# First feed-forward projection by seven block products, tokens in three passes

### What does this kernel compute?

```python
D_MODEL, SEQ, DEC_BATCH, DEC_SEQ, D_FF, CONV_W = 1024, 2048, 8, 4, 2816, 3   # all float32
# layer: x is the prompt (2048 tokens) and 8 sample sequences of 4 tokens, 2080 in all
m = token_mixers(rmsnorm(x, norm_mix_pre), ...)      # ends in merged @ w_out
x = x + rmsnorm(m, norm_mix_post)
f = conv_ffn(rmsnorm(x, norm_ffn_pre), ...)
x = x + rmsnorm(f, norm_ffn_post)

def rmsnorm(x, w):
    return x * lax.rsqrt(jnp.mean(x * x, axis=-1, keepdims=True) + 1e-6) * w

def conv_ffn(h, conv_buf, w_ffn_in, conv_w, conv_b, w_ffn_out):
    u, g = _split(h @ w_ffn_in, (D_FF, D_FF))        # 1024 -> 2 x 2816
    up = jnp.concatenate([conv_buf, u], axis=1)
    c = conv_b
    for j in range(CONV_W):
        c = c + conv_w[j] * up[:, j:j + L]
    y = (jax.nn.gelu(c, approximate=True) * g) @ w_ffn_out
    return y, up[:, L:]
```

### What does the change do?

Two neighbouring weight tiles (u and g of one j) and two neighbouring blocks of tokens form a 2x2 block product over the halves of the 1024 features; it is computed by seven products in place of eight. The tokens go in three passes of 2 x 348, 2 x 346 and 2 x 346 columns, so that there are 3 x 22 = 66 iterations of 7 products of 4 x 3 matmuls. Weights are loaded anew in each pass. Four of the seven weight operands are sums or differences and are made by GpSimd; four of the seven token operands likewise, by GpSimd, once per pass. VectorE adds the products together out of four banks. The norm's squares and sums are taken in the w_out stage, block by block; the scaling of a pass is VectorE's. Weight buffers are now allocated by stage, so that a stage no longer loads the next one's first weights. The diff, cut to its core:

```diff
+PASSES = ((0, 348), (696, 346), (1388, 346))
+class Pairs:
+    SUMMED = (1, 3, 2, 5)
+    BANK = (0, 3, 1, 2, 0, 2, 3)
+    LOADED = (1, 0, 5, 4)
+    TURNED = (3, 1, 2, 6)
+    POOL_LOW = (2, 4, 6)
+    def sum_weights(self, pool, n, pair, slot):
+        raw, s = self.w_raw[slot], self.w_sum
+        a11, a12, a21, a22 = raw[:, 0, 0:4], raw[:, 0, 4:8], raw[:, 1, 0:4], raw[:, 1, 4:8]
+        self.loaded(pool, pair, slot)
+        for i, (x, y, op) in enumerate(((a11, a21, ALU.subtract), (a21, a22, ALU.add), (a22, s[:, 0], ALU.subtract),
+                                        (a12, s[:, 2], ALU.subtract))):
...
+            self.nc.gpsimd.tensor_tensor(s[:, i], x, y, op).then_inc(self.summed.sem, 1)
+    def split_hi(self, act, n, pair, slot, q):
...
+        if (due := self.product.count(7 * (n - 1) + (q + 1))) is not None:
+            act.wait_ge(self.product.sem, due)
+        self.nc.scalar.activation(self.w_hi[:, q], self.weights(slot, q), ACT.Copy).then_inc(self.w_hi_ready.sem, 1)
+    def split_lo(self, dve, n, slot, q):
+        dve.wait_ge(self.w_hi_ready.sem, self.w_hi_ready.count(7 * n + (q + 1)))
+        self.nc.vector.tensor_tensor(self.w_lo[:, q], self.weights(slot, q), self.w_hi[:, q].bitcast(F32), ALU.subtract
+                                     ).then_inc(self.w_lo_ready.sem, 1)
+    def turn(self, pool, p, step):
...
+        out, a, b = ((3, 1, 0), (1, 5, 1), (2, 5, 3), (6, 4, 2))[step]
+        self.nc.gpsimd.tensor_tensor(x[out], x[a], x[b], ALU.subtract).then_inc(self.x_turned.sem, 1)
+    def x_high(self, act, p, q):
...
+        if (due := self.product.count(7 * (self.count * p - 1) + (q + 1))) is not None:
+            act.wait_ge(self.product.sem, due)
+        self.nc.scalar.activation(self.x_hi[:, q, :, :width], self.x_raw[:, q, :, :width], ACT.Copy).then_inc(self.x_hi_ready.sem, 1)
+    def multiply(self, pe, p, n, q):
+        width = PASSES[p][1]
+        out = self.pg.bank[self.BANK[q]][:, :width]
+        pe.wait_ge(self.w_lo_ready.sem, self.w_lo_ready.count(7 * n + (q + 1)))
+        for k in range(4):
+            w_hi, w_lo, x_hi, x_lo = self.w_hi[:, q, k], self.w_lo[:, q, k], self.x_hi[:, q, k, :width], self.x_lo[:, q, k, :width]
+            pe.matmul(out, w_hi, x_hi, start=k == 0 and q < 4, stop=False, skip_group_check=True)
+            pe.matmul(out, w_lo, x_hi, start=False, stop=False, skip_group_check=True)
+            last = pe.matmul(out, w_hi, x_lo, start=False, stop=k == 3, skip_group_check=True)
+        last.then_inc(self.product.sem, 1)
...
 def project_out_phase(...)   # w_out stage, with ahead=pairs
+            def square_x(b):     # ScalarE, at unit 4 of the next block
+                    last = nc.scalar.activation(yn[:, columns], x[:, columns], ACT.Square)
+            def moments(b):      # GpSimd
+                g.tensor_tensor(yn[:, 0:4], yn[:, 0:4], yn[:, 4:8], ALU.add).then_inc(S["moment_added"].sem, 1)
+                g.tensor_tensor(yn[:, 0:2], yn[:, 0:2], yn[:, 2:4], ALU.add).then_inc(S["moment_added"].sem, 1)
+                g.tensor_tensor(moment[:], yn[:, 0], yn[:, 1], ALU.add).then_inc(S["moment_added"].sem, 1)
+            def sums_x(b):       # TensorE, then root_x on ScalarE and invert_x on VectorE
+                nc.tensor.matmul(SUMS[:, :TB], ones[:], moment[:], start=True, stop=True).then_inc(S["x_sums_full"].sem, 1)
...
 def ffn_in_phase(pg, pairs):
+        A, D_, B, C = (pg.bank[i] for i in (0, 3, 1, 2))
+        # VectorE, one iteration n (previous = iteration n - 1)
+                    convolve(*previous(p, n, pair, slot, j))
+                    low(0)
+                    gate(*previous(p, n, pair, slot, j))
+                    low(1)
+                    sum_u2(p, n)         # u2 = p1 + B, after product 3
+                    low(2)
+                    sum_v_c22(p, n)      # v = u2 + C after product 4; g's second half = v + D_
+                    if isinstance(j, int) and 16 <= j < 20 and p < LAST_PASS:
+                        pairs.scale(dve, p + 1, j - 16)
+                    low(3)
+                    low(4)
+                    sum_c12(p, n)        # u's second half = u2 + C, after product 6
+                    low(5)
+                    sum_c21(p, n)        # g's first half = u2 + D_, after product 7
+                    low(6)
+        # TensorE
+            free = {0: "c11_read", 1: "c21_done", 2: "u2_done", 3: "c12_done"}
+            taken = {4: "p1_copied", 5: "v_done", 6: "c22_done"}
+                    for q in range(7):
+                        if q in free and (due := S[free[q]].count(n)) is not None:
+                            pe.wait_ge(S[free[q]].sem, due)
+                        if q in taken:
+                            pe.wait_ge(S[taken[q]].sem, S[taken[q]].count(n + 1))
+                        if isinstance(j, int) and j == 0:
+                            pairs.x_ready(pe, p, q)
+                        pairs.multiply(pe, p, n, q)
```

More of the change, by code:

```diff
@@ L1533, in load_residual @@
                     sp.wait_ge(S["y_stored"].sem, due)
+                if ahead is not None and (due := S["x_squared"].count(b)) is not None:
+                    sp.wait_ge(S["x_squared"].sem, due)
                 sp.dma_start(x[:], residual[:, :, tokens(b)].rearrange("k p t -> p k t")).then_inc(S["residual_in"].sem, 16)
@@ L1542, in body @@
                 for un in range(U):
-                    if tail and un == KK and ahead is not None:
+                    if tail and un == 0 and ahead is not None:
                         sp.wait_ge(S["y_stored"].sem, S["y_stored"].count(2 * 32))
-                        ahead.sync(sp, 0)
+                        ahead.load_norm(sp)
+                        ahead.load_x(sp, 0)
+                        for n in range(2):
+                            ahead.load(sp, n, n // 2, n % 2, n)
                     if first(b) and un + 2 < KK:
@@ L1604, in root, with root_x @@
                 nc.scalar.activation(rstd[:], SUMS[:, :TB], ACT.Sqrt, bias=eps[:], scale=1.0 / D).then_inc(S["y_rooted"].sem, 1)
+            def square_x(b):
+                for half in range(2):
+                    act.wait_ge(S["y_added"].sem, S["y_added"].count(b * 2 + (half + 1)))
+                    columns = slice(4 * half, 4 * half + 4)
+                    last = nc.scalar.activation(yn[:, columns], x[:, columns], ACT.Square)
+                last.then_inc(S["x_squared"].sem, 1)
+            def root_x(b):
+                act.wait_ge(S["x_sums_full"].sem, S["x_sums_full"].count(b + 1))
+                nc.scalar.activation(ahead.rstd[:, tokens(b)], SUMS[:, :TB], ACT.Sqrt, bias=eps[:], scale=1.0 / D
+                                     ).then_inc(S["x_rooted"].sem, 1)
             def body(b, tail):
@@ L1609, in body @@
                         root(b - 1)
+                    if ahead is not None and not first(b):
+                        if un == NORM_AT + 3:
+                            square_x(b - 1)
+                        elif un == U - 1:
+                            root_x(b - 1)
                     if first(b) and un + 2 < KK:
@@ L1650, in norm @@
                 dve.wait_ge(S["y_inverted"].sem, S["y_inverted"].count(b + 1))
+                if ahead is not None and (due := S["moment_added"].count(b * 3)) is not None:
+                    dve.wait_ge(S["moment_added"].sem, due)
                 for n in range(4 * half, 4 * half + 4):
@@ L1658, in add, with invert_x, norm_step @@
                 v.tensor_tensor(x[:, columns], x[:, columns], yn[:, columns], ALU.add).then_inc(S["y_added"].sem, 1)
-            norm_steps = (invert, lambda b: norm(b, 0), lambda b: norm(b, 1), lambda b: add(b, 0), lambda b: add(b, 1))
+            def invert_x(b):
+                dve.wait_ge(S["x_rooted"].sem, S["x_rooted"].count(b + 1))
+                v.reciprocal(ahead.rstd[:, tokens(b)], ahead.rstd[:, tokens(b)]).then_inc(ahead.rstd_ready.sem, 1)
+            def norm_step(b, step):
+                if step == 0:
+                    invert(b)
+                elif ahead is None:
+                    (norm if step < 3 else add)(b, (step - 1) % 2)
+                elif step < 3:
+                    for half in range(2):
+                        (norm if step == 1 else add)(b, half)
             def body(b, tail):
@@ L1665, in body @@
                     if 0 <= un - NORM_AT < 5 and not first(b):
-                        norm_steps[un - NORM_AT](b - 1)
+                        norm_step(b - 1, un - NORM_AT)
+                    if ahead is not None and tail and 2 <= un < 6:
+                        ahead.scale(dve, 0, un - 2)
+                    if ahead is not None and un == U - 1 and not first(b):
+                        invert_x(b - 1)
                     if first(b) and un + 2 < KK:
@@ L1686, in _ @@
                 add(NB - 1, half)
+            if ahead is not None:
+                invert_x(NB - 1)
         @block.gpsimd
@@ L1702, in body @@
```

(128 more changed lines are left out.)

390 lines of the change are left out of this document (257 added, 133 removed).

### What does the profiler show before the change?

One profiled execution on the slowest core, in us unless ns is written; L12 is line 12 of the kernel. 1 busy time (PEld: TensorE's weight loads), 2 busy tenths in 40 slices (PEclk: granted clock), 3 DMA queues, 4 the chain that ended last, 5 costly groups with the idle time before them and its releaser, 6 DMA issues. The chain is left out here.

```text
span 3172.5 us, 42035 instructions
## 1 busy us (share of the span) xinstructions
PE 2961.5 (93%) x15950; PEld 2839.4 (89%) x15950; DVE 1265.0 (40%) x1738; ACT 932.6 (29%) x1669; POOL 338.6 (11%) x349
## 2 busy tenths in 40 slices
PE   4899998999999959989769999999999998999997
PEld 3899997888888859989659999999999998999997
DVE  6200003666666643246682222222222223544453
ACT  4211112444444432245441111111111112443432
POOL 5100001111111012212250000000000000110100
PEclk8999999999999969999879999999999999999998
DMA  3121212333322264545621101110111014543442
GB/s 137 55 73 68 72 68 88 94 89 94 90 87 87 80 218 157 169 153 195 220 81 54 53 27 53 53 47 33 53 53 45 35 53 148 185 152 123 142 146 82
DMA packets 202416, 310.44 MB, mean 98 GB/s; under 512 B 20512, under 2 KB 175712, under 8 KB 199520
## 3 DMA queue, kind: packets, MB, share of 16 engines
q1 hardware_dynamic: 202352, 309.61, 29.3%
HBM read 213.36 MB, written 97.34 MB: 98 GB/s over the span
## 5 line engine op out<-in xcount | busy, mean ns | idle before, releaser
L130 PE MATMUL bank<-h_hi_ffn,w_hi_sb 128*128 128x416 f32 x1760 | 624.4, 355 | 21.3 <-POOL h_lo_ffn L246 17.3
L131 PE MATMUL bank<-h_hi_ffn,w_lo_sb 128*128 128x416 f32 x1760 | 623.2, 354 | 0.0
L132 PE MATMUL bank<-h_lo_ffn,w_hi_sb 128*128 128x416 f32 x1760 | 621.2, 353 | 0.0
L130 PE MATMUL bank<-h_hi_sb,w_hi_sb 128*128 128x416 f32 x1400 | 512.5, 366 | 16.1 <-POOL h_lo_sb L246 15.5
L132 PE MATMUL bank<-h_lo_sb,w_hi_sb 128*128 128x416 f32 x1400 | 494.7, 353 | 0.0
L131 PE MATMUL bank<-h_hi_sb,w_lo_sb 128*128 128x416 f32 x1400 | 493.2, 352 | 0.0
L130 PEld LDWEIGHTS bank<-h_hi_ffn,w_hi_sb 128*128 128x128 f32 x1760 | 336.7, 191 | 27.3 <-issue 24.8
L132 PEld LDWEIGHTS bank<-h_lo_ffn,w_hi_sb 128*128 128x128 f32 x1760 | 333.6, 190 | 4.7
L131 PEld LDWEIGHTS bank<-h_hi_ffn,w_lo_sb 128*128 128x128 f32 x1760 | 333.0, 189 | 0.8
L130 PE MATMUL bank<-src_hi_out,w_hi_sb 128*128 128x416 f32 x880 | 310.7, 353 | 13.3 <-DVE src_lo_out L1643 12.6
L132 PE MATMUL bank<-src_lo_out,w_hi_sb 128*128 128x416 f32 x880 | 311.3, 354 | 0.0
(11 more groups left out here) (274 smaller groups left out, 3938.1 us busy)
## 6 DMA issues: line engine op xcount, KB each, us to landing
z<-z_stage_sb SPq DMA_DIRECT2D x175, 208.0 KB, 1.9
w_raw_sb<-w_ffn_out SPq DMA_DIRECT2D x60, 512.0 KB, 3.5
src_raw_out<-act SPq DMA_DIRECT2D x55, 416.0 KB, 4.2
w_raw_sb<-w_ffn_in SPq DMA_DIRECT2D x44, 512.0 KB, 5.1
act<-x_ffn SPq DMA_DIRECT2D x22, 1024.0 KB, 4.1
w_raw_sb<-w_in SPq DMA_DIRECT2D x35, 512.0 KB, 3.9
gates_mrg<-z SPq DMA_DIRECT2D x80, 208.0 KB, 2.5
w_raw_sb<-w_out SPq DMA_DIRECT2D x25, 512.0 KB, 3.5
```

The lines of the kernel that those rows point to most:

```text
L130: pe.matmul(out, w_hi, x_hi, start=first, stop=False)
L131: pe.matmul(out, w_lo, x_hi, start=False, stop=False)
L132: return pe.matmul(out, w_hi, x_lo, start=False, stop=last)
```

### How long did it take before?

| what | value |
|---|---|
| time, median of 3 | 3175.97 us |
| span of the profiled execution | 3172.5 us (its own time is among the three above, which the page does not tell apart) |
| TensorE matmul busy | 2961.5 us, 93% of the span |
| TensorE weight loads busy | 2839.4 us, 89% |
| VectorE, ScalarE, GpSimd busy | 1265.0, 932.6, 338.6 us |
| mean granted TensorE clock | 0.967 of full speed |
| first and last matmul on w_out's source (`src_hi_mix`) | 1370.7 and 1559.7 us |
| first and last matmul on the ffn norm's output (`h_hi_ffn`) | 1601.9 and 2634.0 us |
| first matmul on the second projection's source (`src_hi_out`) | 2647.3 us |
| ScalarE split of 128x1024 weights, of 128x832 of h | 1072 ns, 895 ns |
| GpSimd copy of 128x16 | 1028 ns |

### What was expected?

TensorE was taken to bound the ffn stage. Savings of 106 + 34 less costs of 10, 18, 8 and 10 made 94 us less, about 3082; 3083 us was predicted, range 3055 to 3125.

### Faster or slower?

Run time went up by 0.98%.

The changed kernel takes 3205.76 us (median of 4, 3204.24 to 3208.55) against 3174.8 us before in the same runs: ratio 1.0098, 95% interval 1.0084 to 1.0113. It is slower by 31 us; 3083 was forecast. The profiled execution has a span of 3202.7 us.

What follows compares the result with a forecast made beforehand.

Steps and rivals of the forecast that it cites:

- Fewer columns per matmul: ffn stage: 5544 matmuls of 346 to 348 columns, about 161 ns each, take 892 us, 106 less than before.
- The strongest rival: ffn stage: fp32r weight loads under long matmuls need 189 ns, 1048 us plus stalls, about 3230 in all; chance of slower 0.06.
- 10 us of small stalls: ffn stage: VectorE slows beside busy GpSimd, and sum v has only 1.4 us of slack before the sixth product; costs 10 us.
- 18 us for the two pass changes: ffn stage: GpSimd's turned token operands hold up ScalarE and with it the sums, 8 to 10 us per pass change.
- First iteration 8: Start of the ffn stage: the first iteration costs 8 us.
- the norm's 34 us: ffn stage: some 34 us of norm and slow clock besides the matmuls fall away.
- The gap before the ffn stage hardly changes: Gap ahead of ffn: squares, GpSimd's adds (7 us) and reciprocal stay serial, block 0's scaling and splitting goes; about 40 us stays.
- Stage starts and tail: Weights no longer loaded ahead cost 3 us at two stage starts, the longer tail 4; the sum takes 10.
- The rival in which the sums merely arrive late: ffn stage, posed for the experiments: late GpSimd sums cost through dependence; unused sums would give 3165 to 3185 us; no chance given.

### Why was the prediction wrong?

The main cause of the measured 31 us loss: the change gives GpSimd long tensor_tensor work (264 operand sums in the ffn stage, token operands, norm sums in the w_out stage), and VectorE's instructions with two SBUF operands stand still while it runs. That makes VectorE the bound of the projection and eats its gain. With the width of GpSimd's weight sums cut to 2 columns, and all of VectorE's work left, the kernel took 3129.4 us; with the same sums at full width, computed but unused, it took 3203.5. With the later passes' token operands and the norm's first two adds cut as well, and one queue of loads reordered, it took 3079.0. A second cause stands in the w_out stage: the norm's sums that were moved there cost 37 us, and GpSimd's long adds are only a part of that.

The time forecast, 3083 us, and the one measured, 3205.8, are 123 us apart. Some 86 of them lie between the first and the last matmul of the ffn stage (928 us by the forecast's terms, 1014 measured), and 40 in the w_out stage, for which the sum had no term.

- **Fewer columns per matmul.** Forecast: 5544 matmuls of about 161 ns, 892 us. Right in rate: with the weight sums cut TensorE was saturated, and 1257 matmuls took 200 us, 159 ns each. The strongest rival, weight loads that bind at 189 ns, is refuted by the same number: loads show 0.19 us each, yet start every 0.16 us. The gain was there, and was lost again to waits.
- **"10 us of small stalls" on VectorE in the ffn stage.** This is the step that failed. VectorE's own work was well added up: about 10 us per iteration were forecast, and it was 10.5 of 13.37 with the weight sums cut (157.4 us busy in 200). What was mis-sized is the collision with GpSimd. A row of the kernel before had shown a VectorE multiply at a mean of 1057 ns beside a busy GpSimd against 646 elsewhere, and that was taken as a mild stretching of a few instructions. It is no stretching: an instruction waits until GpSimd's ends, 0.69 us becoming up to 3.68. In the steady stretch the mean split is 1.10 us in place of 0.69. For seven splits that is 2.9 us an iteration, part of it under the end of the instruction before, and VectorE's busy time rises by 2.3 us, to 12.9 of 14.02 us. So the sum v, with 1.4 us of slack by the prediction's estimate, comes late: 89.4 us of waits in the ffn stage. Removing the weight sums' width alone gave 74 us.
- **"18 us for the two pass changes."** The source was named rightly (GpSimd's turned token operands), the size was not, and neither was the way: ScalarE was to be held up by them. TensorE idled 24 us between 1900 and 1990, and 21 between 2250 and 2330. The turned operands take 3.4 us each, as forecast (3.3), but VectorE stands still behind each of them too: its gate of 0.88 us took 3.67, and the split behind it 3.58 in place of 0.69. They were worth 27 us when cut on top of the rest, by the difference to the sum of the single effects.
- **"First iteration 8", and the norm's 34 us that "fall away".** These two were too favourable. In the first 56.1 us of the new stage TensorE took 231 matmuls, which are 37 us at 159 ns, so 19 us were lost there. The 34 us had held slow clock besides the norm, and slow clock came again: the granted clock was 0.74 in the first 21.1 us. In the kernel that took 3079.0 us the first 56.4 us held 289 matmuls, and 10 us were lost.
- **"The gap before the ffn stage hardly changes", and nothing for the w_out stage itself.** The gap did stay (42 us both times), but the w_out stage ahead of it went from 189 to 230 us, and the sum had no term for that. With the norm's sums left out of it (and VectorE's norm steps again one per unit) the stretch up to the ffn stage fell by 37 us, to 234.4, against 231.2 before: 27 of them in the stage and 10 in the gap. So moving the norm's sums there cost 37 us, about what the norm and the slow clock had cost in the ffn stage (34). Within these 37, GpSimd's two long adds were worth 13.7 us when cut to 2 columns. How the remainder divides among squares, regrouped norm steps and the added root and reciprocal was not measured. One part of it shows in waits: ScalarE waited 22.4 us for GpSimd's first add of squares, against 8.4 before and 8.3 with the norm's sums left out. The queue of 4.8 MB of loads ahead of the last block's w_out weights was worth 10 us when reordered. It comes on top of the 37: with the norm's sums left out ScalarE still waited up to 14.9 us at once for these weights, and the stage was still 13 us longer than before.
- **Stage starts and tail.** Forecast 10 us; the gap behind the ffn stage grew from 13 to 19 us and the first w_out matmul came 1.5 us later. This term was about right.

The rival in which the sums merely arrive late is refuted: with the splits no longer waiting for any sum, but the sums still computed, the kernel took 3203.5 us, as good as unchanged.

### What carries over to other kernels?

Before giving GpSimd work that it has time for, list what VectorE does at that moment. In this kernel splits, gate, convolution and norm multiplies, which read two tensors from SBUF, were all found waiting for the end of a GpSimd instruction beside them, and a tensor_scalar from SBUF to SBUF was too. So cost each of them as waiting for all of it where the two can meet, and count free time for the two engines together. A saving of columns on a saturated TensorE is real only if every sum on VectorE that frees or feeds a bank keeps its slack at those lengths. A prologue moved into another stage has to be costed in that stage, with its place in the DMA queue, and not only struck out of the first.

### What was not expected of the hardware?

A VectorE tensor_tensor with two SBUF operands of 0.69 us took up to 3.68 us beside GpSimd instructions of 3.4 us, while the sums of 346 and 348 columns with one operand in PSUM stayed at 0.50 to 0.52 us throughout. A tensor_scalar of 0.63 us, which reads one tensor from SBUF and writes to SBUF, took up to 3.51 us. It works both ways: in the w_out stage GpSimd's first add of squares, 128x416 and 1.08 us at its shortest, took up to 6.18 us. Its median of 4.52 us comes from VectorE's two residual adds of 1.84 us each, here from 1428.21 to 1431.89:

```profile
L1943 POOL TENSOR_TENSOR acc_mix<-sq_mix x5: 1084/4520/6180, 1390.8 to 1573.2; 128x416 f32<-128x416 f32 x5
```
```profile
1428.21 3.68 DVE L1875 TENSOR_TENSOR x_mix<-x_mix,y_normed_mix 128x1664 f32<-128x1664 f32 x2
```
```profile
1428.31 4.52 POOL L1943 TENSOR_TENSOR acc_mix<-sq_mix 128x416 f32<-128x416 f32 x1 [14.51 <-ACT sq_mix L1796]
```

For the same add before, where VectorE makes one residual add per unit, the trace has 1.54 us at most, and with the norm's sums left out and the steps again one per unit 1.47. The Trainium skill, SBUF — State Buffer, section "Who interferes with whom", says that the order of issue decides which of the two stands still. The trace agrees for the first instruction on either side: GpSimd's token operand began 0.24 us before the gate, and the gate waited; VectorE's residual add began 0.10 us before GpSimd's add, and GpSimd waited. But GpSimd's add also waited for the second residual add, which began 1.8 us after it. There the measurement decides: behind a queue of VectorE instructions GpSimd waited for more than the one that was running.
